# Adding the modulation tile behind the activation's lower part instead of ahead of its weighing

**Trace summary.** How to read it: one execution, slowest core, us unless ns; L and a number is a source line. 1 busy time by engine, 2 the same in 40 slices (tenths; PEclk the granted TensorE clock), 3 DMA queues, 4 the chain that set the end, 5 groups by cost and what they waited for, 6 DMA issues and landing times. The chain is left out here.

```text
span 2559.6 us, 37713 instructions
## 1 busy us (share of the span) xinstructions
PE 2521.5 (99%) x13430; PEld 2139.9 (84%) x13430; DVE 2020.0 (79%) x2907; ACT 1463.7 (57%) x1922; POOL 0.2 (0%) x4
## 2 busy tenths in 40 slices
PE   9999999999999999999999999999999999999998
PEld 5799889897888888888888898878888888888887
DVE  6789368896878878786858855569889989898887
ACT  4654243385555555555644434467777777777766
POOL 0000000000000000000000000000000000000000
PEclk8999999999999999999999999999999999999999
DMA  8422334425887888785434555269999999999996
GB/s 334 168 100 99 126 123 155 153 83 196 333 292 277 278 276 281 275 279 190 154 108 148 186 184 174 89 214 371 341 374 354 348 369 362 352 353 363 357 336 251
DMA packets 223779, 627.60 MB, mean 245 GB/s; under 512 B 15344, under 2 KB 23568, under 8 KB 223376
## 3 DMA queue, kind: packets, MB, share of 16 engines
q1 hardware_dynamic: 223632, 625.64, 69.5%
HBM read 619.29 MB, written 6.29 MB: 244 GB/s over the span
## 5 line engine op out<-in xcount | busy, mean ns | idle before, releaser
L4001 DVE TENSOR_TENSOR wide_low<-wide,wide_high 128x2048 fp32r<-128x2048 f32 x288 | 657.7, 2289 | 89.0 <-ACT wide_high L3858 86.1
L3858 ACT ACTIVATE wide_high<-wide 128x2048 fp32r<-128x2048 f32 x288 | 552.5, 1919 | 205.4 <-PE bank L3660 107.7
L233 DVE TENSOR_TENSOR expert_tile_low<-slot,expert_tile_high 128x1024 fp32r<-128x1024 f32 x216 | 264.5, 1225 | 116.7 <-ACT expert_tile_high L225 116.3
L225 ACT ACTIVATE expert_tile_high<-slot 128x1024 fp32r<-128x1024 f32 x216 | 227.8, 1054 | 144.0 <-DVE expert_tile_low L233 69.5
L3656 PE MATMUL bank<-wide_high,xg_high 128*128 128x512 f32 x768 | 302.9, 394 | 0.9 <-issue 0.9
L3657 PE MATMUL bank<-wide_high,xg_low 128*128 128x512 f32 x768 | 299.7, 390 | 0.0
L3660 PE MATMUL bank<-wide_low,xg_high 128*128 128x512 f32 x768 | 205.8, 390 | 0.4 <-DVE wide_low L4001 0.4
L256 PE MATMUL bank<-h_parts,expert_tile_high 128*128 128x512 f32 x704 | 175.7, 392 | 0.0
L3660 PEld LDWEIGHTS bank<-wide_low,xg_high 128*128 128x128 f32 x768 | 144.0, 188 | 31.2 <-DVE wide_low L4001 1.1
L3656 PEld LDWEIGHTS bank<-wide_high,xg_high 128*128 128x128 f32 x768 | 144.3, 188 | 30.1 <-issue 1.7
L3657 PEld LDWEIGHTS bank<-wide_high,xg_low 128*128 128x128 f32 x768 | 144.4, 188 | 28.7
(11 more groups left out here) (628 smaller groups left out, 4866.9 us busy)
## 6 DMA issues: line engine op xcount, KB each, us to landing
wide<-in_moe_gu SPq DMA_DIRECT2D x192, 1024.0 KB, 6.3
wide<-in_moe_d SPq DMA_DIRECT2D x96, 1024.0 KB, 6.6
slot<-in_peer_u SPq DMA_DIRECT2D x128, 512.0 KB, 3.6
slot<-in_peer_v SPq DMA_DIRECT2D x128, 512.0 KB, 3.5
ada_slot<-in_ada_w SPq DMA_DIRECT2D x76, 512.0 KB, 4.4
slot<-in_w_in SPq DMA_DIRECT2D x72, 512.0 KB, 3.5
slot<-in_ffn_gu SPq DMA_DIRECT2D x48, 512.0 KB, 3.5
ada_later<-in_w_ada SPq DMA_DIRECT2D x24, 512.0 KB, 10.0
```

The costliest lines, as they stand in the source:

```text
L225: core.nc.scalar.activation(self.tile_hi[:, place % 2], core.slot[u][:], ACT.Copy).then_inc(self.hi_ready.sem, 1)
L233: core.nc.vector.tensor_tensor(self.tile_lo[:, place % 2], slot[:], self.tile_hi[:, place % 2].bitcast(F32), ALU.subtract)\
L3858: nc.scalar.activation(w_hi[n % NB][:].rearrange("p c n -> p (c n)"), wide[n % U][:], ACT.Copy).then_inc(hi_ready.sem, 1)
L4001: nc.vector.tensor_tensor(w_lo[n % NB][:].rearrange("p c n -> p (c n)"), wide[n % U][:], w_hi[n % NB][:].rearrange("p c n -> p (c n)").bit ...
```

**Starting point.**

| what | value |
|---|---|
| time, median of 3 runs | 2559.84 us |
| the profiled execution: its own time | 2561.45 us |
| its span in the trace | 2559.6 us |
| granted TensorE clock, mean | 0.997 |
| TensorE busy, whole span | 2521.5 us (99%) |
| VectorE busy, whole span | 2020.0 us (79%) |
| ScalarE busy, whole span | 1463.7 us (57%) |
| window 950 to 1000 us: TensorE, VectorE, ScalarE busy | 50.00, 40.85, 27.17 us |
| the same window: granted clock, DMA share | 1.00, 0.80 |
| window 1200 to 1220 us (behind the stage): TensorE busy | 18.00 us |

**Task.**

```python
def block(t):
    ...
    g = jax.nn.softmax(top_s, axis=-1)
    act = jax.nn.gelu(jnp.einsum('thkd,td->thk', expert_u[idx], t).astype(jnp.float32))
    return jnp.einsum('thk,thkd->td', (g * act).astype(t.dtype), expert_v[idx])
```

**Patch.** In each half-round that has a modulation tile, VectorE's call of `add_tile` moves from behind the sum of halves to behind the lower part of the activation. All operations and their operands stay.

```diff
             def round_(j):
                 for w in range(2):
                     sum_halves(w, 2 * j + w + 1)
-                    if j < BESIDE:
-                        add_tile(AMID + 2 * j + w)
                     dve.wait_ge(geled.sem, geled.at(w + 2) + j * 2)
                     weigh(w, E + w, act_g[:, w, :], j * 2 + (E + w), j * 2)
                     lower(2 + 2 * w, j + B0)
                     dve.wait_ge(used.sem, used.at(E + 2 * w - 1) + j * 4)
                     act_to_low(w, E + w, j * 2)
+                    if j < BESIDE:
+                        add_tile(AMID + 2 * j + w)
                     lower(3 + 2 * w, j + B0)
```

**Effect.** New time over old: 1.0032, so close to no change.

The kernel takes 2567.97 us (median of nine runs, 2564.47 to 2573.64) against 2560.62 us before (nine runs, 2555.26 to 2566.38). The medians differ by 7.4 us, a factor of 1.0029; the ratio on record is 1.0032, with a 95% interval of 1.0022 to 1.0043, which is 5.6 to 11.0 us. So the kernel is slower, by little but clear of the noise. The profiled execution took 2573.64 us, the longest of the nine, so its span is not to be compared with that of before; its stages are. The rounds lie later than stated above: before the change the first of the 88 sums of halves starts at 719.02 us and the last at 1212.44, so the window of 1200 to 1220 us still holds part of the last round.

The account below looks back on a forecast made before the run. TensorE was taken to bound the rounds, at 5.51 us a half-round; eight would take 7 x 5.72 + 5.9 = 45.9 against 45.2 us, ten groups costing 7 to 8 us: likeliest 2567 us, between 2560.5 and 2573.

Parts of the forecast that it names:

- No gain was to be had: In the rounds touched, TensorE is busy all 50 us from 950 to 1000 us; an earlier weighing can win nothing.
- The length of the turn: VectorE's turn from one sum of halves to the next, with the moved addition: 5.72 us, 0.21 above TensorE's 5.51.
- The half-round with the row sums: Once in eight half-rounds: short product gives 5.2 us, but TensorE's row sums (1.05 us) delay upper part; estimated 5.9 us.
- The way to the other side: Short product and row sums cancel the long turns' loss: eight half-rounds 45.2 us, time stays 2560 us; within 0.2% 0.28.

**Why the prediction was right, and where one term was off.**

**The cause.** The change takes the addition out of a time in which VectorE waits for ScalarE anyway, and puts it into a closed chain of VectorE and ScalarE: sum of halves, GELU, upper part of the tile, its lower part, the activation's lower part, addition, second lower part, next sum. One turn of it takes 5.73 us, while TensorE needs 5.51 us for a half-round. So TensorE, which had no recorded idle time in these rounds before, now waits for the activation's lower part, between its products of the `peer_u` tile and those with the new activation.

It does not wait in each half-round. From 800 to 1150 us of the traces, that lower part had a reserve (the time between being ready and being needed) of 0.34 to 0.41 us in nearly all ordinary half-rounds before. After the change the reserve is 1.2 us in the half-round with the row sums, 0.40 and 0.18 us in the next two, and in the other five of eight TensorE starts 0.05 to 0.06 us behind it; it starts as close behind it in the run where the trace records TensorE as waiting. Five waits of 5.73 - 5.51 = 0.22 us are 1.10 us; eight half-rounds took 46.40 us against 45.31, 1.09 us more.

With the addition at half its width (the kernel leaves out half of the modulation sums), in the same place and with the same transfers, the half-rounds fell back to 5.46 and 5.57 us, 5.51 in the mean, and the kernel took 2558.45 us (0.9992 of the time before, 0.9982 to 1.0001). With a further VectorE product of 128x256, which adds 0.33 us to the turn, the half-round grew to 6.06 us and the kernel took 2590.96 us (1.0118, 1.0101 to 1.0135); the same product in the order before cost nothing that shows (2561.45 us, 1.0004, 0.9994 to 1.0014).

**No gain was to be had: right.** The prediction held that an earlier weighing can win nothing, as TensorE was busy without a pause in these rounds. Before the change the second lower part waited for ScalarE, which waited for TensorE; with the half-wide addition that is so again, and the half-rounds are TensorE's.

**The length of the turn: right.** It was worked out as 5.72 us from distances between starts in one half-round of the kernel before; after the change it is 5.72 or 5.73 in almost every ordinary half-round.

**The half-round with the row sums: right in kind, too small.** The prediction gave it 5.9 us; it takes about 6.3, and that is the term that was mis-sized. The prediction had the turn at 5.2 us with the short addition and added 0.7 us for the row sums' 1.05, without saying why 0.35 us should vanish; they do not. TensorE's products with the new tile start 1.78 us behind the sum of halves (949.10 - 947.32) where in the ordinary half-round it is 0.68 (965.77 - 965.09), 1.10 us later. Without this delay the second upper part would have been done at about 951.33 - 1.10 + 1.06 = 951.29, and the short addition lets VectorE go on at about 950.71 + 0.66 = 951.37: nothing is left between the two that could take up a delay, so it comes through whole, 5.73 - 0.53 + 1.10 = 6.30. Eight half-rounds take 46.40 us, not 45.9; before it was 45.31, not 45.2. What the prediction did not see is the other face of the row sums: they hold TensorE up, so the lower part's reserve is restored there, and two long turns pass before TensorE waits again.

**The way to the other side fell.** The prediction's strongest case against itself was that the short addition and the row sums cancel what the long turns lose, with no loss at 45.2 us for eight. They do not: in VectorE's turn the row sums' delay eats the short addition's gain of 0.53 us and 0.57 us more, and eight took 46.40 us.

**The loss needs an unbroken row of long turns.** With the addition moved in only one of two half-rounds, a turn of 5.73 us is followed by one of about 5.30 and the kernel took 2561.54 us (1.0004, 0.9994 to 1.0014). One late turn alone, 0.22 us, fits into the reserve of the activation's lower part, 0.34 to 0.41 us before the change; in that run it fell to between 0.11 and 0.20 us behind most of the long turns and grew again.

**The time.** 2567 us was forecast, 2567.97 measured. That the two agree within 1 us is partly luck, since the sum was too small by the term above: the 80 half-rounds of the profiled executions take 463.14 against 451.96 us, 11.2 us more, of which the seven half-rounds behind them give back 0.5, where the prediction had 7 to 8. The medians differ by 7.4 us. The 10.7 us that remain lie inside the interval (5.6 to 11.0), near its upper end. Outside the stage the six profiled executions differ among themselves, by 3.6 us ahead of it and 7.2 us behind it, in no order that follows the change. Whether another stage gives some 3 us back can't be told from that, and stays open.

**What to carry to other kernels.**

A slot in an engine's order in which it would wait for another engine is free room; an operation taken out of it and put behind the wait can lengthen the chain of both engines, though no engine does more work. Before moving an operation, add up one turn of the closed chain it will stand in, by distances between starts, and compare it with the bounding engine's turn. Here 0.22 us too much in each ordinary turn of 5.51 cost 1.09 us in eight turns, and in every second turn less than 0.1. A periodic extra on the bounding engine has to be put into that sum at the turn in which it falls, with the reserve that is left there and not the usual one, and with the reserve that it restores behind it.

**What the runs showed of the hardware.**

TensorE's busy time can hide a wait. This is the window of 950 to 1000 us after the change (us; busy time and instructions of TensorE, weight loads, VectorE, ScalarE and GpSimd; granted clock, DMA share, GB/s):

```profile
950.00:1000.00 50.00, 50.00 (x249) 41.14 (x248) 39.32 (x52) 25.37 (x42) 0.00 (x0) 1.00 0.78 276
```

TensorE is busy for 50.00 of 50 us, as before the change, at the same granted clock of 1.00, and yet eight half-rounds take 46.40 us that took 45.31. From 800 to 1150 us that loses 350 / 46.40 x 1.09 = 8.2 us; the trace records 0.3 us of idle time there, and a mean of 410 ns instead of 394 for the products behind the wait. Even with a further VectorE product of 128x256 in the turn, where eight half-rounds take 48.40 us and the same 350 us lose 350 / 48.40 x 3.09 = 22.3 us, it records 10.4 us of idle time ahead of these products. The Trainium skill says in "Perfetto Trace Analysis", section Identifying the Most-Contended Engine, that the busy share of matmuls is no good measure of how close TensorE is to its roofline, because they are pipelined, and offers the share of peak arithmetic and the busy share of the weight loads instead. The trace agrees: weight loads fall from 41.78 to 41.14 us in this window, and from 291.34 to 286.36 us from 800 to 1150 us. The plainest sign is the count of turns: 62 sums of halves before and 60 after in these 350 us.

The releaser that the trace names can be wrong where several waits end together: for ScalarE's second upper part it named VectorE's lower part in the half-round of before that starts at 950.89 us (ScalarE's start at 954.15), and TensorE's products of the `peer_u` tile's upper part (line 256) in the one of after that starts at 965.09. In both ScalarE starts 0.17 us after the recorded end of TensorE's eight products (952.00 + 1.98 and 965.77 + 1.98). By the kernel's own waits it needs, beside the load of its tile, those products and the lower part of two tiles earlier, which before the change was done at 949.75 + 1.23 = 950.98 us; so it was most likely TensorE in both.
